# Five block steps instead of four in the first column half of the down products, and ordinary pairs split two chunks at a time

## The diff under test

`N_BLOCK` goes from 4 to 5: in the first half the pairs 0 to 4 are block steps, in the order 5, 0, 1, 6, 2, 3, 7, 4 (block steps 0 to 4, ordinary 5 to 7). The weights' stream is laid out in the same order. The hidden tiles of five pairs, not four, get their sums. All ordinary pairs of the halves that have block steps are rounded and split by one operation of 2048 columns for both chunks: nothing is issued at the first chunk, and at the second ScalarE waits for both to land and for TensorE to free both slots. Two small buffers move.

```diff
-N_BLOCK = 4
+N_BLOCK = 5
 LATE_OUT = 2
-BLOCK_ORDER = ((4, 0, 5, 1, 6, 2, 7, 3), (3, 4, 0, 5, 1, 2, 6, 7))
-BLOCK_STEPS = ((0, 1, 2, 3), (0, 1, 2))
+BLOCK_ORDER = ((5, 0, 1, 6, 2, 3, 7, 4), (3, 4, 0, 5, 1, 2, 6, 7))
+BLOCK_STEPS = ((0, 1, 2, 3, 4), (0, 1, 2))
...
+WIDE_CHUNKS = {}
+for _l, _g, _q in BLOCK_PHASES:
+    for _t in range(8):
+        for _e in range(2):
+            _c = (B_MLP2 if _l else B_MLP1) + 64 * _g + 32 + 16 * _q + 2 * _t + _e
+            if _c not in BLOCK_CHUNKS:
+                WIDE_CHUNKS[_c] = _e
...
-        mixed_lo = [mixed_lo[:, k, :] for k in range(4)]
+        mixed_lo = [mixed_lo[:, k, :] for k in range(4)] + [sb("mixed_lo4", COLS, F32R, at=at_L)[0]]
...
-                      sb("part7", COLS, F32, at=at_br + 92 * COLS)[0]])
+                      sb("part7", COLS, F32, at=at_sq)[0]])
...
 # ScalarE, prep
+                part = None if c.terms else WIDE_CHUNKS.get(c.base)
+                if part == 0:
+                    return
+                if part == 1:
+                    act.wait_ge(landed[slot - 1], c.div(NSLOT).times(16).value(16))
                 act.wait_ge(landed[slot], c.div(NSLOT).times(16).value(16))
                 if c.least() >= NSLOT:
                     act.wait_ge(s.mm_done, c.value(1 - NSLOT))
...
+                if part == 1:
+                    A(whi[:, slot - 1:slot + 1, :], raw[:, slot - 1:slot + 1, :], ACT.Copy).then_inc(s.hi_done, 2)
+                    return
                 A(whi[:, slot, :], raw[:, slot, :], ACT.Copy).then_inc(s.hi_done, 1)
...
 # VectorE, prep
+                part = None if c.terms else WIDE_CHUNKS.get(c.base)
+                if part == 0:
+                    return
                 dve.wait_ge(s.hi_done, c.value(1))
+                if part == 1:
+                    both = slice(slot - 1, slot + 1)
+                    TT(wlo[:, both, :], raw[:, both, :], whi[:, both, :].bitcast(F32), SUB).then_inc(s.lo_done, 2)
+                    return
                 TT(wlo[:, slot, :], raw[:, slot, :], whi[:, slot, :].bitcast(F32), SUB).then_inc(s.lo_done, 1)
...
 # VectorE, mlp
                     if ends:
-                        fixed = 8
+                        fixed = 2 * N_BLOCK
```

More of the change, by code:

```diff
@@ L352, in program @@
         half = sb("half", 2 * T)[0].rearrange("p (k t) -> p k t", t=T)
-        sq = sb("sq", 2 * T)[0].rearrange("p (k t) -> p k t", t=T)
+        sq, at_sq = sb("sq", 2 * T)
+        sq = sq.rearrange("p (k t) -> p k t", t=T)
         t1 = sb("t1", T)[0]
         t2 = sb("t2", T)[0]
-        L = sb("L", 384)[0]
+        L, at_L = sb("L", 384)
         PTs = sb("PTs", 384)[0]
```

## What the kernel has to compute

```python
# first_block
h = rms_norm(x, norm_mlp_g[l])
x = x + jnp.square(jax.nn.relu(h @ w_mlp_up[l])) @ w_mlp_down[l]
# hybrid_layer
u = rmsnorm(x, g_mlp) @ w_up
return x + jnp.square(jax.nn.relu(u)) @ w_down
```

## The kernel as it stood

| | before |
|---|---|
| median of the runs | 2666.14 us |
| profiled execution, its own time | 2667.68 us |
| its span | 2666.0 us |
| granted TensorE clock, mean | 0.999 |
| TensorE matmul busy | 2656.8 us (100%), 13478 matmuls |
| weight load busy | 2243.8 us (84%) |
| VectorE busy | 1988.2 us (75%), 2876 instructions |
| ScalarE busy | 1369.1 us (51%), 1865 instructions |
| DMA | 511.06 MB, 192 GB/s in the mean |

### One profiled run, no edit

The page is one execution under the profiler, slowest core; times in us unless marked ns, Lnnn a source line. Parts: engine busy times, 40 slices in busy tenths (PEclk is TensorE's granted clock), DMA queues, the critical chain, the costliest instruction groups (busy, mean ns, idle before and its releaser), DMA issues.

```text
span 2666.0 us, 39598 instructions
## 1 busy us (share of the span) xinstructions
PE 2656.8 (100%) x13478; PEld 2243.8 (84%) x13478; DVE 1988.2 (75%) x2876; ACT 1369.1 (51%) x1865; POOL 30.3 (1%) x64
## 2 busy tenths in 40 slices
PE   9999999999999999999999999999999999999999
PEld 7888888888888888888888888888788888888887
DVE  5687876555555778798797577878787977879886
ACT  6455555444444554555554454456555555455453
POOL 0100000000000000000000000000000000000000
PEclk9999999999999999999999999999999999999999
DMA  7655556666665566566566555545555665656565
GB/s 275 227 173 188 185 169 195 207 198 194 204 192 186 177 197 202 185 195 199 187 207 203 189 178 172 175 151 189 171 173 189 199 197 189 205 188 195 186 202 175
DMA packets 141721, 511.06 MB, mean 192 GB/s; under 512 B 16134, under 2 KB 16439, under 8 KB 141464
## 3 DMA queue, kind: packets, MB, share of 16 engines
q1 hardware_dynamic: 136312, 493.86, 57.4%
q0 software_dynamic: 3840, 12.86, 1.5%
q10 hardware_dynamic: 1440, 2.62, 0.3%
HBM read 505.08 MB, written 4.21 MB: 191 GB/s over the span
## 4 chain that ended last, share of the span: by engine, by line
PE 94%; DVE 4%; DMA 1%; ACT 1%; issue 1%; SPq 0%; ACTq 0%; DVEq 0%
PE acc L1952 26%; PE acc L1953 13%; PE acc L1967 5%; PE acc L1984 4%; PE acc L1986 4%; PE acc L1985 4%; PE pS L1984 3%; PE pT L1986 3%; PE pS L1986 3%; PE pT L1984 3%; PE pS L1985 3%; PE pT L1985 3%; PE acc L1968 2%; PE pO L1984 1%; PE pO L1985 1%; PE pO L1986 1%
## 5 line engine op out<-in xcount | busy, mean ns | idle before, releaser
L1104 DVE TENSOR_TENSOR wlo<-raw,whi 128x1024 fp32r<-128x1024 f32 x938 | 1144.3, 1223 | 456.3 <-ACT whi L614 450.5
L614 ACT ACTIVATE whi<-raw 128x1024 fp32r<-128x1024 f32 x938 | 990.5, 1057 | 802.4 <-PE pT L1986 246.7
L1952 PE MATMUL acc<-a_w,whi 128*128 128x512 f32 x2944 | 1046.2, 400 | 0.1
L1953 PE MATMUL acc<-a_w,wlo 128*128 128x256 f32 x2944 | 827.3, 281 | 0.0
L1952 PEld LDWEIGHTS acc<-a_w,whi 128*128 128x128 f32 x2944 | 553.6, 188 | 137.8 <-issue 0.8
L1953 PEld LDWEIGHTS acc<-a_w,wlo 128*128 128x128 f32 x2944 | 556.6, 189 | 0.7
L1967 PE MATMUL acc<-a_w,whi 128*128 128x512 f32 x592 | 214.8, 405 | 0.0
L1968 PE MATMUL acc<-a_w,wlo 128*128 128x256 f32 x592 | 165.9, 280 | 0.0
L825 ACT ACTIVATE t<-acc 128x256 f32<-128x256 f32 x128 | 49.1, 383 | 176.8 <-PE acc L1953 175.1
L1967 PEld LDWEIGHTS acc<-a_w,whi 128*128 128x128 f32 x592 | 111.4, 188 | 27.0 <-issue 2.0
L1500 DVE TENSOR_TENSOR t<-acc,t 128x256 f32<-128x256 f32 x128 | 54.1, 423 | 79.2 <-ACT t L825 79.0
(11 more groups left out here) (496 smaller groups left out, 3962.5 us busy)
## 6 DMA issues: line engine op xcount, KB each, us to landing
raw<-stream SPq DMA_DIRECT2D x938, 512.0 KB, 3.4
gbias<-gateb POOLq DMA_DIRECT2D x12, 256.0 KB, 3.8
X<-x_rows POOLq DMA_DIRECT2D x4, 512.0 KB, 6.8
bias_scratch<-brow POOLq DMA_DIRECT2D x8, 256.0 KB, 5.7
q<-bias_scratch POOLq DMA_DIRECT2D x8, 256.0 KB, 4.0
out<-X ACTq DMA_DIRECT2D x8, 256.0 KB, 5.2
xF<-x SPq DMA_DIRECT2D x6, 256.0 KB, 6.9
bias<-bias_scratch POOLq DMA_DIRECT2D x8, 128.0 KB, 3.6
```

Of the source, the lines that this page charges most:

```text
L614: A(whi[:, slot, :], raw[:, slot, :], ACT.Copy).then_inc(s.hi_done, 1)
L1104: TT(wlo[:, slot, :], raw[:, slot, :], whi[:, slot, :].bitcast(F32), SUB).then_inc(s.lo_done, 1)
L1952: MM(ps, wh, wide[:, k0 + k, :], start=start and k == 0, stop=False, skip_group_check=True)
L1953: last = MM(ps[:, 0:T], wl, wide[:, k0 + k, 0:T], start=False, stop=not start and k == KC - 1, skip_group_check=True)
```

## Forecast, written ahead of the run

TensorE was taken as the bound, with VectorE lacking reserve at the second half's first block step. Six groups at 3.4 us plus 2 us for the seventh gave 22 us, hence 2688, taken as 2686 us for overlap, range 2673 to 2696.

## On the chip

New time over old: 1.0141, so slower.

| | before | after |
|---|---|---|
| median | 2666.16 us (2665.62 to 2667.29) | 2703.36 us (2702.96 to 2705.56) |
| ratio | | 1.0141, 95% interval 1.0125 to 1.0157 |
| profiled execution, its own time | 2667.68 us | 2702.96 us |

The account below looks back on a forecast made before the run.

Parts of the forecast that it names:

- the copy 3.4 us later: Second half's first block step: VectorE's copy of the partial sums ends near 1199.4 instead of 1196.1, in each of six groups.
- 1 us of delay at the start: Start of a half: VectorE's first wide operation waits for both halves' rounding, delaying it 1 us.
- the sum's 2688 us: Whole kernel: 6 x 3.4 + 2 = 22 us slower, saved matmuls included, hence 2688 us; taken as 2686 for overlapping hand-overs.
- It saves 0.7 us by wide operations: VectorE's work up to the copy of the partial sums: operations of 2048 columns save 0.7 us.
- hardly 0.1 us a pair: VectorE, ordinary pair: an operation of 2048 columns takes about 2.29 us by slope, saving hardly 0.1 us a pair.
- Up to 3 us of idle time: VectorE ahead of the copy: up to 3 us of idle time saved, part of which stays as hand-overs between engines.
- the walk: Following VectorE's schedule to the copy of the partial sums, ending near 1199.4, after stalls at adjacent block couples.
- TensorE is the bound, and seven times three matmuls less are worth 4.8 us: TensorE is busy practically the whole span; one pair made a block step in seven halves saves 21 matmuls, 4.8 us.
- A block step costs VectorE 7.08 us and a pair 2.35, so the half overruns: A half asks VectorE for about 42 us plus 3 us of corner sums, while TensorE needs 38.1.
- 38.1 us: TensorE's time for a half after the change, set against VectorE's about 42 us plus 3 us of corner sums.
- the place of the stalls: Down product: TensorE stalls at the second step of each adjacent block couple, before the late copy of the partial sums.
- The strongest way to the other side: VectorE's idle time and the lead of four chunks absorb all extra work; time falls by 4.8 us to 2661.4 us.

## Afterwards

### Why the prediction was wrong in size and right in direction

The prediction was 2686 us, 2673 to 2696; the kernel takes 2703.36 us. It said slower by 20 us and it is 37.2.

**The main cause of the outcome.** TensorE waits for VectorE in the down products, for two reasons of nearly equal size, each shown by a run that has it alone. The fifth block step, with the weights still rounded and split chunk by chunk, makes the kernel 18.2 us slower. The wide operations (2048 columns, both chunks of a pair at once), with four block steps in the old order, make it 16.0 us slower. Together that is 34.2 of 37.2 us; the other 3.0 us come only with both and were not taken apart. With five block steps, no wide operation, and the weight sums cut to 64 columns for nearly all block steps ("light sums" below, part of the computation left out), it takes 2659.38 us, 6.05 us less than before, and the view of waits lists none in the down products.

**Where it is decided.** At the first block step of the second half TensorE needs VectorE to have copied the old partial sums out of their PSUM banks. The table gives VectorE's times from the half's start (TensorE's first matmul of the first half), as means of the six groups that have both halves, and the length of the down product, in us:

| | first weight sums start | copy of the partial sums ends | whole down product |
|---|---|---|---|
| before | -2.53 | 52.56 | 82.67 |
| five block steps alone | -2.51 | 55.41 | 85.53 |
| wide operations alone | -0.50 | 54.87 | 85.16 |
| both, the kernel after | -0.53 | 57.91 | 88.20 |

Each down product gets longer by what the copy ends later, to 0.2 us. TensorE also stops at each couple of adjacent block steps (11.1 to 11.7 us in place of 9.52), but those stops are inside this lateness and do not come on top of it.

**The failed step: what the wide operations cost.** The prediction walked VectorE's schedule and had the copy 3.4 us later: 4.7 us for the fifth block step's work and 1 us of delay at the start, less 0.7 us that wide operations save and less the idle time that is taken up, which by this sum is 1.6 us. So it had the fifth block step at 3.1 us and the wide operations at 0.3. Measured alone, they are 2.9 and 2.3 us, and both together 5.4. The block step's share was right; the wide operations' share is 2.0 us too small in each of six groups, 12 of the 15 us between the sum's 2688 us and the 2703 measured. Both of its terms were mis-sized, as follows.

**"1 us of delay at the start": twice that.** The rows of one group, kernel before and then after:

```profile
1141.02 0.69 DVE L1121 TENSOR_TENSOR sums<-raw 128x512 f32<-128x512 f32 x1
1143.55 0.40 PE L1984 MATMUL pO<-whi,b_w 128*128 128x512 f32 x1
...
1146.31 0.69 DVE L1144 TENSOR_TENSOR sums<-raw 128x512 f32<-128x512 f32 x1
1146.83 0.40 PE L2007 MATMUL pO<-whi,b_w 128*128 128x512 f32 x1
```

VectorE begins the first weight sums 2.53 us ahead of the half's start before and 0.52 us ahead after, so 2.0 us later. The table shows the same with wide operations alone and nothing of it with five block steps alone. The wide operation starts only when ScalarE has finished both chunks (1.91 us where one took 1.06) and passes nothing on until it has done both itself (2.29 where one took 1.22). The prediction charged it with ScalarE's part alone.

**"It saves 0.7 us by wide operations": it saved nothing.** From the first weight sums to the end of the copy VectorE takes 55.1 us before and 55.4 with wide operations alone, 57.9 with five block steps alone and 58.4 with both: 0.3 to 0.5 us more. The 0.7 did not follow from the prediction's own "hardly 0.1 us a pair" either, as five ordinary pairs stand ahead of the copy. The durations say 2 x 1.223 - 2.291 = 0.155 us for a pair. But narrow operations start 1.13 us before what follows them (1182.77 and 1183.90 before), and a wide one 2.21 us before at best (1188.58 and 1190.79 after): 0.05 us a pair. Against it stands that each wide operation begins only when both chunks are rounded: VectorE's idle time in this stretch grew from 3.9 us to 4.5 in the mean with wide operations alone, and from 2.4 us with five block steps alone to 3.0 with both. The Trainium skill, in "Perfetto Trace Analysis", section "Optimizing Scalar/DVE Operations", says that the profiled latency of an operation's fixed part is about twice the engine time, as the half for the write acknowledgement overlaps with the next instruction, and that grouping into larger operations can help throughput if the engine is saturated. The trace agrees that part of what durations promise is hidden, 0.155 us against 0.05. It agrees on throughput too, for wide operations alone took VectorE's busy time from 1988.2 to 1982.6 us; but the kernel was 16.0 us slower, as the results came later.

**"Up to 3 us of idle time" taken up, of which part stays: about right.** With five block steps alone the copy is 2.9 us later for 4.7 us of work, so 1.8 us were taken up, where the walk's sum has 1.6. Part of the idle time that is left has a reason that the walk had not: ahead of the last block step VectorE stands for weights that have not landed, 0.95 us in the group of the rows shown, 0.24 in the mean of the six groups after, 0.51 with five block steps alone and 0.07 before.

**TensorE is the bound, and seven times three matmuls less are worth 4.8 us: right.** The run without the two causes gains 6.05 us. A down product takes 0.95 us less in it: three matmuls at 0.227 us, and 0.3 us that the kernel before waited for the copy in each second half, which the light sums removed.

**A block step costs VectorE 7.08 us and a pair 2.35, so the half overruns: right, with a slip in TensorE's side.** In the kernel after, the second block step of a couple takes VectorE from 1154.09 to 1161.29, 7.20 us. Cutting the work on the sums and nothing else took 24.3 us off the kernel with five block steps and narrow operations. For TensorE the prediction wrote 38.1 us; five block steps at 4.76 and three pairs at 5.44 are 40.1, and a first half took 40.2 us with five block steps and light sums. The slip makes the overrun look 2 us larger, but the walk did not use it.

**A wait left out.** The prediction walked from block step to block step and to the copy. TensorE's first ordinary pair of the second half also needs a corner sum, by which VectorE adds a finished PSUM bank into the result and so empties it. Before, VectorE had it ready; now VectorE starts it at 1190.79, and TensorE's next matmul, due at 1190.96, starts at 1191.68. The last block step of the first half takes 0.8 us longer by this in the mean of the six groups. With four block steps it went when the first two pairs of the second half were narrow, and it stayed with light sums (2.7 us in six waits), so the wide operation in front of it is enough to cause it; with five block steps and narrow operations the last block step is 0.2 to 1.4 us long too, as VectorE is late there by the work itself. In the kernel after it does not add to the loss: from 1181.37 to the copy VectorE goes on without a pause of over 0.22 us, so TensorE's stop is part of the copy's 5.4 us. With light sums, where TensorE does not wait for the copy, it is 0.6 of the 0.7 us a group that wide operations cost.

**The sum** is then, from the starts of TensorE's matmuls: 88.2 us for a down product against 82.7, 5.5 us in each of six groups in place of 3.4, and 4.0 us in place of 2 in the seventh (44.30 against 40.83 for its first half, and 5.93 against 5.44 for the pair behind it), 37.1 us. The direction came out right, as did the count of seven halves and six groups and the place of the stalls, at the second step of each couple.

The strongest way to the other side (VectorE's idle time and the lead of four chunks absorb the work, 2661.4 us) did not come. A time below it, 2659.38 us, came only with narrow operations and most of the work on the weight sums left out.

### What to carry to other kernels

When the bounding engine is fed by another one with no reserve, price a merged operation by when its result is handed on, not by its duration: here it saved VectorE 0.05 us at best and handed on 2.0 us later. Find every place where the bound engine needs something of the feeder (split weights, sums, a bank emptied, a copy made), and write down the reserve of each before and after; the one that binds last sets the loss. Then ask of each part of a change whether it would pay with the feeder's other work gone: here the fifth block step did (6.05 us faster with light sums), and the wide operations did not even then (7.8 us of loss against the same kernel with narrow ones). A feeder that also frees the buffers orders the next loads late: one chunk was ordered 2.1 us later and landed 2.9 us later than before, so that taking back the wide operation behind it won 0.1 us.

### What the runs showed of the hardware and the profile

The waits view shows too little for a TensorE whose matmuls follow each other in 0.227 us but are drawn 0.39 us long. It names 25.3 us of new waits where the down products lost 37.1 us net and 41.9 us with the matmuls saved. A matmul that has to wait hides 0.16 us (0.39 - 0.227) of the wait behind its predecessor's drawn end and is drawn longer itself (0.47 to 0.50 us), and waits shorter than 0.16 us, for example the 0.1 us that a pair with a wide operation mostly loses (5.54 us in place of 5.44), are in no row of the view at all. This fits TensorE's busy time, which rose by 8.9 us with 21 matmuls fewer. Distances between starts find these waits. The Trainium skill's "Perfetto Trace Analysis", section "Identifying the Most-Contended Engine", calls the busy share of the matmul row no good measure of how close a kernel is to the roofline, because matmuls are pipelined. These rows agree: TensorE is busy for 99% of the span of the kernel after, which is 37.2 us slower.

The granted clock stayed at 0.999 to 1.0 of full speed in all runs; the pauses of TensorE in the down products, 1.5 us at most, did not lower it.
